# Attention masks moved from GpSimd to VectorE and the heads' softmax products to ScalarE, with a third bias buffer and an earlier weight split, in one hybrid encoder layer

**Profile.** One profiled execution on the slowest core, in us unless ns is written; L12 is line 12 of the kernel. 1 busy time (PEld: TensorE's weight loads), 2 busy tenths in 40 slices (PEclk: granted clock), 3 DMA queues, 4 the chain that ended last, 5 costly groups with the idle time before them and its releaser, 6 DMA issues.

```text
span 763.1 us, 11868 instructions; the slowest of 8 cores (761.3 to 763.1 us)
## 1 busy us (share of the span) xinstructions
PE 749.7 (98%) x4414; PEld 680.4 (89%) x4414; DVE 641.2 (84%) x885; ACT 397.1 (52%) x631; POOL 320.7 (42%) x220
## 2 busy tenths in 40 slices
PE   7999999999999999999999999999999999999996
PEld 5789999999999999999999998999877677678885
DVE  4889999988989898989896788799567898799996
ACT  3644464434444444343434354651456677688885
POOL 0348897877686868686868500100001210000000
PEclk9999999999999999999999999999999999999999
DMA  8357140404040404030413295693039978899992
GB/s 255 108 149 223 43 154 14 166 1 166 2 149 18 143 25 138 29 138 30 133 34 119 75 260 200 227 308 134 27 104 315 305 269 296 288 314 325 323 317 87
DMA packets 41697, 122.29 MB, mean 160 GB/s; under 512 B 3880, under 2 KB 4008, under 8 KB 41384
## 3 DMA queue, kind: packets, MB, share of 16 engines
q1 hardware_dynamic: 38304, 111.95, 45.2%
q10 hardware_dynamic: 3336, 9.59, 4.1%
HBM read 121.00 MB, written 3.15 MB: 163 GB/s over the span
## 4 chain that ended last, share of the span: by engine, by line
PE 76%; DVE 11%; issue 3%; POOL 3%; DMA 3%; ACT 3%; SPq 0%; DVEq 0%; ACTq 0%
PE ps L674 23%; PE ps L676 23%; PE ps L675 23%; DVE w_lo L497 3%; POOL f_lo L561 2%; PE ps L861 2%; PE ps L730 2%; ACT w_hi L1169 1%; DMA x<-x_in 1%; DMA bias<-bias_rows 1%; PE ps L1099 1%; DVE s_lo L555 1%; DMA w_raw<-weights 1%; DVE sums_b L1632 1%; DVE probs L1889 1%
## 5 line engine op out<-in xcount | busy, mean ns | idle before, releaser
L674 PE MATMUL ps<-s_hi,f_hi 128*128 128x320 f32 x560 | 173.0, 309 | 0.0
L676 PE MATMUL ps<-s_hi,f_lo 128*128 128x320 f32 x560 | 172.8, 309 | 0.0
L675 PE MATMUL ps<-s_lo,f_hi 128*128 128x320 f32 x560 | 172.8, 309 | 0.0
L561 POOL TENSOR_TENSOR f_lo<-w_raw,f_hi 128x512 fp32r<-128x512 f32 x84 | 122.4, 1470 | 22.2 <-ACT f_hi L1178 22.2
L674 PE MATMUL ps<-hid_hi,f_hi 128*128 128x320 f32 x352 | 109.5, 311 | 0.2 <-DVE up_value L1665 0.2
L676 PE MATMUL ps<-hid_hi,f_lo 128*128 128x320 f32 x352 | 108.6, 309 | 0.0
L675 PE MATMUL ps<-hid_lo,f_hi 128*128 128x320 f32 x352 | 108.6, 309 | 0.0
L674 PEld LDWEIGHTS ps<-s_hi,f_hi 128*128 128x128 f32 x560 | 105.1, 188 | 0.1
L675 PEld LDWEIGHTS ps<-s_lo,f_hi 128*128 128x128 f32 x560 | 105.1, 188 | 0.1
L676 PEld LDWEIGHTS ps<-s_hi,f_lo 128*128 128x128 f32 x560 | 105.1, 188 | 0.0
L497 DVE TENSOR_TENSOR w_lo<-w_raw,w_hi 128x1024 fp32r<-128x1024 f32 x75 | 94.0, 1272 | 6.6 <-ACT w_hi L1169 5.3
(11 more groups left out here) (231 smaller groups left out, 1536.9 us busy)
## 6 DMA issues: line engine op xcount, KB each, us to landing
w_raw<-weights SPq DMA_DIRECT2D x153, 512.0 KB, 6.7
w_wide<-weights SPq DMA_DIRECT2D x54, 512.0 KB, 9.9
x<-x_in SPq DMA_DIRECT2D x8, 320.0 KB, 8.8
bias_rows<-rel_ext ACTq DMA_DIRECT2D x1, 2560.0 KB
bias<-bias_rows ACTq DMA_DIRECT2D x8, 320.0 KB, 7.8
gates<-b_gate ACTq DMA_DIRECT2D x1, 1536.0 KB, 13.3
mem_tok<-mem_in ACTq DMA_DIRECT2D x1, 1024.0 KB, 7.0
w_raw<-weights SPq DMA_DIRECT2D x2, 256.0 KB, 5.3
```

What stands on the lines that cost most here:

```text
L561: nc.gpsimd.tensor_tensor(f_lo[:, f_slot(p), :], whole_piece(p)[0], f_hi[:, f_slot(p), :].bitcast(F32), ALU.subtract).then_inc(f_lo_done, 1)
L674: nc.tensor.matmul(dst, sh, mh, start=start, stop=False)
L675: nc.tensor.matmul(dst, sh, ml, start=False, stop=False)
L676: return nc.tensor.matmul(dst, sl, mh, start=False, stop=stop)
```

**Starting point.**

| what | value |
|---|---|
| median of 3 runs | 765.29 us (765.23 to 766.53) |
| the profiled execution, device time | 764.93 us |
| its span (slowest core, 3) | 763.1 us |
| spans of the 8 cores | 761.3 to 763.1 us (cores 3 and 6: 763.1, core 7: 761.5) |
| PE busy | 749.7 us (98%) |
| DVE busy | 641.2 us (84%) |
| ACT busy | 397.1 us (52%) |
| POOL busy | 320.7 us (42%) |
| weight units landing, median | 6.7 us (w_raw), 9.9 us (w_wide) after issue |
| bias loads landing, median | 7.8 us after issue |

**Reference program.**

```python
proj = h @ w_in[l]                      # q, k, v, memory queries, gate logits
scores = einsum(q, kb) * 64 ** -0.5
bias = rel_bias[:, clip(dist)]          # one learned bias per head and distance
scores = where(valid, scores + bias, -1e30)
p = softmax(scores); o = p @ vb
gates = sigmoid(g_logits + b_gate)      # three gates of 1024 columns
y = gates[0] * y_conv + gates[1] * y_att + gates[2] * y_mem
```

**Modification.** A third buffer for biases (`bias_2`, laid over tiles of the convolution that are dead once it is turned); a head's bias is loaded one turn earlier, and that of head 2 before the turns begin. DVE adds the masks: those of heads 0 to 2 just before the value copies, those of heads 3 to 7 at the end of turns 4 to 8. The multiplication of a head's probabilities by the reciprocal goes from DVE to ACT (`normalise_head`), behind the copy of the turned probabilities and the rounding of a product. The weight parts run one unit further ahead, and the first of a turn's two low parts stands between DVE's maximum and its reciprocal, where DVE waits for the exponentials; ACT makes one high part behind the exponentials and one at the end of the turn. The value copies are mixed with low parts, and the maxima of item 1 stand ahead of the last value copy.

```diff
 ITEMS = MEM_ITEMS + HEADS
+BIASES = 3
...
         om_hi, om_lo = into("om_hi", [P, MH, P], F32R), into("om_lo", [P, MH, P], F32R)
+        into = x_region()
+        into("before_conv", [P, 4 * BANK + CT * CROWS])
+        bias_2 = into("bias_2", [P, LOC])
         into = x_region()
...
             sem("mem_loaded"), sem("gates_loaded"), sem("mask_loaded"), sem("gains_loaded"))
-        bias_loaded = [sem("bias_loaded0"), sem("bias_loaded1")]
+        bias_loaded = [sem(f"bias_loaded{i}") for i in range(BIASES)]
         rows_stored, y_stored = sem("rows_stored"), sem("y_stored")
...
         gained_out, out_done, out_done_act = sem("gained_out"), sem("out_done"), sem("out_done_act")
+        def bias_of(h):
+            return bias_2[:] if h % BIASES == 2 else bias[:, h % BIASES, :]
...
                                     pattern=[[-1, P]], channel_multiplier=1).then_inc(ident_ready, 1)
-            def mask_bias(h):
-                pool.wait_ge(bias_loaded[h % 2], 16 * (h // 2 + 1))
-                nc.gpsimd.tensor_tensor(bias[:, h % 2, :], bias[:, h % 2, :], mask[:],
-                                        ALU.add).then_inc(bias_masked, 1)
...
                     cut_lo(pool, nc.gpsimd, u, w_lo_pool)
-                if u == U_V:
-                    pool.wait_ge(mask_loaded, 16)
-                    mask_bias(0)
-                    mask_bias(1)
-                if u in range(U_GATE + 10, U_GATE + 10 + 2 * (HEADS - 2), 2):
-                    mask_bias((u - U_GATE - 6) // 2)
...
             def load_bias(h):
-                if h >= 2:
-                    act.wait_ge(max_done, MEM_ITEMS + h - 1)
-                act.dma_start(bias[:, h % 2, :], bias_rows[h]).then_inc(bias_loaded[h % 2], 16)
+                if h >= BIASES:
+                    act.wait_ge(max_done, MEM_ITEMS + h - BIASES + 1)
+                act.dma_start(bias_of(h), bias_rows[h]).then_inc(bias_loaded[h % BIASES], 16)
...
             act.wait_ge(conv_turned, 1)
+            load_bias(2)
             nc.scalar.activation(conv_tok[:], bank(1), ACT.Copy, accum_out=lcol[:, 0:1]).then_inc(ln_sum_done, 1)
...
+            def normalise_head(n):
+                c = 2 * (n % 2)
+                act.wait_ge(rcp_done, n + 1)
+                copy(probs[:, n % 2, :], probs[:, n % 2, :], norm_done, scale=stat[:, 2, c:c + 1])
             for n in range(ITEMS + 1):
...
                     exps(n)
-                    if MEM_ITEMS <= n < HEADS:
-                        load_bias(n)
+                    if MEM_ITEMS <= n < HEADS - 1:
+                        load_bias(n + 1)
                 split_hi(min(U_GATE + 2 + 2 * n + 1, U_MIX - 1) + CUT)
...
                     round_out(probs_of(n - 2)[0])
+                if MEM_ITEMS <= n < ITEMS:
+                    normalise_head(n)
+                split_hi(min(U_GATE + 2 * n + 4, U_MIX - 1) + CUT)
...
                     dve.wait_ge(p_turned, n - 1)
-                    nc.vector.tensor_tensor_reduce(split(probs[:, n % 2, :]), halves(3), split(bias[:, h % 2, :]), -1.0,
+                    nc.vector.tensor_tensor_reduce(split(probs[:, n % 2, :]), halves(3), split(bias_of(h)), -1.0,
                                                    BIG, ALU.add, ALU.min, stat[:, 0, c:c + 1]).then_inc(max_done, 1)
+            def mask_bias(h):
+                if h == 0:
+                    dve.wait_ge(mask_loaded, 16)
+                dve.wait_ge(bias_loaded[h % BIASES], 16 * (h // BIASES + 1))
+                nc.vector.tensor_tensor(bias_of(h), bias_of(h), mask[:], ALU.add).then_inc(bias_masked, 1)
...
                 nc.vector.reciprocal(stat[:, 2, c:c + w], stat[:, 1, c:c + w]).then_inc(rcp_done, 1)
-                dve.wait_ge(rcp_done, n + 1)
-                for e in range(w):
-                    s = probs[:, n % 2, e * MEM:(e + 1) * MEM] if n < MEM_ITEMS else probs[:, n % 2, :]
-                    i = nc.vector.tensor_scalar(s, s, stat[:, 2, c + e:c + e + 1], None, ALU.mult)
-                i.then_inc(norm_done, 1)
+                if n < MEM_ITEMS:
+                    dve.wait_ge(rcp_done, n + 1)
+                    for e in range(w):
+                        s = probs[:, n % 2, e * MEM:(e + 1) * MEM]
+                        i = nc.vector.tensor_scalar(s, s, stat[:, 2, c + e:c + e + 1], None, ALU.mult)
+                    i.then_inc(norm_done, 1)
...
             normalise_probs(0)
+            for h in range(BIASES):
+                mask_bias(h)
+            def keep_values(r):
+                nc.vector.tensor_copy(vals[:, r, :], bank(V_BANK[r])).then_inc(v_out, 1)
             dve.wait_ge(w_used, U_V + 4)
-            for r in range(LT):
-                if r == 2:
-                    split_lo(U_GATE + CUT)
-                nc.vector.tensor_copy(vals[:, r, :], bank(V_BANK[r])).then_inc(v_out, 1)
+            keep_values(0)
+            keep_values(1)
+            split_lo(U_GATE + CUT)
+            keep_values(2)
+            split_lo(U_GATE + 1 + CUT)
+            keep_values(3)
+            split_lo(U_GATE + 2 + CUT)
+            maxima(1)
+            keep_values(4)
...
-            for n in range(ITEMS + 1):
-                if 0 < n < ITEMS:
+            for n in range(1, ITEMS + 1):
+                if 1 < n < ITEMS:
                     maxima(n)
-                if n % 2 == 0 and n >= 2:
+                split_lo(min(U_GATE + 2 + 2 * n, U_MIX - 1) + CUT)
+                if n % 2 == 0:
                     logits(n // 2 - 1)
-                if 0 < n < ITEMS:
+                if n < ITEMS:
                     normalise_probs(n)
...
                     cut_out(probs_of(n - 2)[0])
+                if BIASES < n <= HEADS:
+                    mask_bias(n - 1)
             logits(len(MIX) - 1)
```

**Forecast.** TensorE (PE), busy 98%, was taken as the bound, stalled by late DVE work; removing losses of 0.58, 1.58, 0.28 and 0.87 us (3.3 us) would take the median from 765.29 to 762.0 us, range 760.9 to 764.3 us.

**Outcome.** The edit hardly moved the run time (-0.49%).

The changed kernel takes 761.9 us in the median of four executions (761.0 to 762.1), against 765.3 us in five of the kernel before (765.2 to 766.5): 3.4 us between the medians, a ratio of 0.9951 (95% interval 0.9939 to 0.9963). The profiled execution takes 762.09 us with a span of 760.3 us; its slowest core is now core 0.

A forecast was written before the change was run, and what follows sets the result against it.

The forecast's parts named there:

- PE's losses, step by step: PE on core 3: 0.58 us ahead of the heads, turn 5 1.58, turn 7 0.28, turn 9 0.87; together 3.31 us.
- The opening: PE ahead of the heads: idle 0.21 us before a gate unit and 0.37 before the first head's scores, 0.58 us recovered.
- Masks from POOL to DVE, a third buffer: DVE gains eight 0.82 us additions; POOL's slowing, up to 1.35 us per turn's low part, ends; bias loads leave the path.
- Products from DVE to ACT: DVE loses eight products of 0.55 us; ACT takes 0.83 us each, at most 8.4 of 10 us busy.
- DVE's loop: DVE per turn: +0.27 us, up to -1.35 us; 9.3 to about 7.5 of 10 us; 0.7 us wait filled by a low part.
- the exchange: On DVE, a 0.82 us mask addition replaces a 0.55 us product: 0.27 us more per head.
- New waits: Odd turns: margins of 2.8 us for ACT's product and 1.9 us for DVE's maximum, so no new wait reaches PE.
- t: End of an odd turn's values product on PE; ACT's high part was expected at t+2.5, DVE's maximum at t+2.9.
- Weights run dry: Rival: late in the second block, weight loads do not move earlier; gain ends at 1.65 us, 763.6 us; chance 0.10.
- ACT's product late: Rival: ACT misses its margin in odd turns; 0.5 us late gives 763.5 us, 1.1 us late gives 765.3; chance 0.13.
- DVE stays the bound: Rival: reordering fills nothing, the added mask work lengthens DVE's loop by 2.2 us and PE waits: 767.5 us; chance 0.07.
- The reordering doesn't do what it says: Rival: after odd turns DVE waits for ACT's high part, next exponentials wait too; half the gain, 763.6 us; chance 0.10.

The follow-up runs named there:

- all-but-the-split: Changed kernel with the old order of high and low weight parts and value copies: 764.8 us against 764.9 us for the kernel before, ratio 0.9999.
- the split: New order of high and low weight parts, value copies mixed with low parts; alone on the kernel before: 761.1 us against 764.9 us, ratio 0.9953.
- experiment 2: Changed kernel with weight parts and value copies in the old order, other parts kept: 764.8 us, ratio 0.9999 to the kernel before.
- experiment 4: Kernel before with third bias buffer and earlier loads, masks on POOL; then with masks on DVE too, products staying on DVE; no total times given.

**Why the prediction was right, and where its reasons were not.**

The forecast, 762.0 us against 761.9 measured, and the place of the gain were right: PE's losses between the value products and the mixing all went, and nothing took their place.

- **PE's losses, step by step.** Turn 5 gave 1.59 us (1.58 forecast), turn 7 0.29 (0.28). The opening gave 0.89 for 0.58 and turn 9 gave 1.16 for 0.87. These two terms were mis-sized because I read them from idle entries; the stretches were longer than their idle entries say, so a stretch's length is the measure (in all-but-the-split, idle entries of 0.27 + 0.22 + 0.22 us stand for 0.05 + 0.33 + 1.12 + 1.06 us of longer turns and mixing). The sum of core 3 was 4.0 instead of 3.31 us. That the time came out right all the same is luck in this: core 0, which ends last after the change, started the stage 1.06 us later than core 3 had and took back the surplus.
- **"Masks from POOL to DVE, a third buffer."** The slowing by POOL (up to 1.36 us, though four of the six additions on core 3 did it and not each) and the late bias of head 2 were seen rightly, and with the old order they do decide where PE stalls. But to end them was neither enough (0.9999) nor needed (0.9953).
- **"Products from DVE to ACT."** 0.83 us each, as taken; ACT's share came to 7.2 to 8.7 of 10 us, where 8.4 at most was forecast. That "DVE loses eight of 0.55 us" failed as a gain: with the old order each becomes a longer wait for the high part (0.20 to 0.78 us), and DVE's loop stays at 12.61 us with the products on either engine. With the split, 1.1 us leave two turns and a wait of 0.73 us comes in.
- **"DVE's loop."** This is the step that failed, though its sum survived. I priced the exchange at 0.27 us per turn from busy times and made the filled wait an addition ("on top"). By the runs, the exchange costs about 0.95 us per turn without the split (10.7 to 12.6 us in two turns) and 0.75 us with it (8.9 to 10.4), which takes back most of the 1.35 us that POOL's absence brings at best, and the filling of the waits is what gives the gain: 10.7 to 8.9 us in two turns. That the exchange loads DVE holds, and the true load is larger than 0.27 us, since the cheaper half had been hidden. On the two operations the Trainium skill (VectorE: DVE Perf Modes, "The perf-mode tier table") has an f32 tensor_scalar in SBUF at twice the rate of a tensor_tensor; the trace agrees in the direction, 0.55 against 0.82 us for 128x640, but not in the factor.
- **"New waits."** On core 0 the product starts 0.6 us after the values product, the high part ends at 599.9 and the maximum is read at 599.7 to 600.5 us, as laid out from t. The transposes come 601.62 - 598.96 = 2.7 us after the product (2.8 forecast).
- **The rivals.** *Weights run dry*: PE is idle for nothing from the stage's start to the end of the second block, so no. *ACT's product late*: not here; it takes about 1.5 us more, and then only the end pays. *DVE stays the bound*: its condition, that the reordering filled nothing, was made in experiment 2; the time was that of the kernel before (764.8 us), not 767.5, since POOL's slowing ended as well. *The reordering doesn't do what it says*: DVE does wait for high parts (4.0 us), but ahead of nothing that PE needs soon.

Why the mixing is 1.06 us longer both in all-but-the-split and with ACT's two extra copies, while no idle entry of PE stands in it, can be read from the waits of PE's weight loads (PEld, the loads into TensorE itself, not the DMA's), here in the mixing of all-but-the-split (core 4) and, in the last line, of the changed kernel (core 0):

```profile
PEld ps L670 <- DVE w_lo L505: 1.3, 3, 0.5
...
PEld ps L670 <- DVE o_lo L1943: 0.5, 1, 0.5
...
PEld ps L670 <- DVE w_lo L505: 0.2, 1, 0.2
```

Against the changed kernel PE falls behind in four steps of 0.31, 0.13, 0.31 and 0.31 us, each at one of those four loads: DVE's low parts come late there too. Why moving the products to ACT makes them later by the 0.7 us of experiment 4 stays open.

**What to carry to other kernels.**

An engine that takes part in a loop with others is not judged by its busy time: write out the chain from one of its instructions to the same one a round later, waits included, and compare it with the bounding engine's round. Work taken off such a chain ahead of a wait can merely lengthen the wait (12.61 us here with and without the products); independent work put into the wait shortens the round. And before a change of four parts is kept whole, its cheapest part is tried alone: here a few moved lines gave all that the third buffer, the masks' move and the products' move were thought to be needed for.

**What the runs showed of the hardware.**

- An addition on POOL and one of DVE's low parts that meet it take turns, and the one that starts second lasts longer by about the time for which they overlap. In the six traces with masks on POOL, all eight cores: 116 low parts began ahead of an addition that they overlap by more than 0.3 us, and took 1.21 to 1.23 us as when alone, while these additions took 1.70 to 2.63 us instead of 1.53; of 82 that began behind one (or within 0.01 us of it), 81 took 1.50 to 2.62 us. The product by a column, 0.55 us alone, took 1.62 us on core 4 with the third buffer alone, behind POOL's addition of 602.82 to 604.36 us.
- DVE's operations that read the scores or logits from PSUM were not lengthened: in the trace before, the logits of 603.37 us on core 3 took 0.69 us, beside POOL's addition of 603.37 to 604.91 us, and those of 590.21 us, with no addition beside them, 0.69 us too.
- The eight cores reach the stage after different times, each counted from its own first instruction: 555.0 to 557.15 us after the change, up to 2.2 us apart, though each does the same work. So which core ends last, and what of a gain in one stage reaches the time, differs by execution.
